# Two one-group shifts in the order of the expert selection of a two-block transformer kernel

**Profiler page.** How to read it: one execution, slowest core, us unless ns; L and a number is a source line. 1 busy time by engine, 2 the same in 40 slices (tenths; PEclk the granted TensorE clock), 3 DMA queues, 4 the chain that set the end, 5 groups by cost and what they waited for, 6 DMA issues and landing times. The chain is left out here.

```text
span 2395.3 us, 30455 instructions
## 1 busy us (share of the span) xinstructions
PE 2250.7 (94%) x11914; PEld 1929.4 (81%) x11914; DVE 1808.9 (76%) x3679; ACT 726.7 (30%) x966; POOL 644.4 (27%) x532
## 2 busy tenths in 40 slices
PE   8999999999999999999999999998566799999991
PEld 7888888889999999989888888887565566766661
DVE  8767687578999896664799976656799965766668
ACT  4345556534344434443111111111654200000000
POOL 0000000000000000000647556656100255666664
PEclk9999999999999999999999999999899999999996
DMA  6554454546844444564999999999410399999998
GB/s 225 193 177 175 161 174 158 196 174 196 244 159 176 159 168 149 189 251 176 355 357 376 392 367 414 414 413 411 165 51 27 113 414 415 413 414 414 415 412 322
DMA packets 128591, 633.09 MB, mean 264 GB/s; under 512 B 14656, under 2 KB 14656, under 8 KB 86080
## 3 DMA queue, kind: packets, MB, share of 16 engines
q1 hardware_dynamic: 48816, 346.64, 38.3%
q0 software_dynamic: 74736, 275.81, 30.1%
q10 hardware_dynamic: 4896, 8.70, 1.2%
HBM read 626.84 MB, written 4.26 MB: 263 GB/s over the span
## 5 line engine op out<-in xcount | busy, mean ns | idle before, releaser
L2124 DVE SCALAR_TENSOR_TENSOR scan_ws<-work,weight_raw,scan_ws 128x1024 f32<-128x1024 f32 x254 | 326.3, 1285 | 159.4 <-DMA work<-in_peer_v_rows,weight_raw 148.2
L991 PE MATMUL ps<-weight_raw,pairs 128*128 128x512 f32 x1024 | 440.9, 593 | 2.0 <-DMA weight_raw<-in_peer_v_dense 1.3
L949 PE MATMUL ps<-work,weight_raw 128*128 128x256 f32 x2048 | 442.5, 379 | 0.0
L949 PEld LDWEIGHTS ps<-work,weight_raw 128*128 128x128 f32 x2048 | 388.9, 190 | 52.7
L991 PEld LDWEIGHTS ps<-weight_raw,pairs 128*128 128x128 f32 x1024 | 303.6, 297 | 137.5 <-DMA weight_raw<-in_peer_v_dense 2.1
L568 POOL DMA_INDIRECT work<-in_peer_v_rows,weight_raw x256 | 308.4, 1205 | 382.5 <-PE ps L962 136.3
L1571 DVE TENSOR_TENSOR weight_low<-weight_raw,weight_high 128x2048 fp32r<-128x2048 f32 x145 | 331.8, 2288 | 102.1 <-ACT weight_high L1089 102.0
L2075 DVE SCALAR_TENSOR_TENSOR work<-work,scan_ws 128x1024 f32<-128x1024 f32 x216 | 261.1, 1225 | 131.3 <-DMA work<-in_peer_u_rows,weight_raw 121.3
L639 PE MATMUL ps<-operand_parts,weight_high 128*128 128x512 f32 x1456 | 354.8, 396 | 3.3 <-DVE slots L1557 1.2
L553 POOL DMA_INDIRECT work<-in_peer_u_rows,weight_raw x216 | 274.5, 1271 | 306.9 <-DVE work L2075 138.6
L639 PEld LDWEIGHTS ps<-operand_parts,weight_high 128*128 128x128 f32 x1456 | 268.8, 188 | 61.1 <-issue 7.5
(11 more groups left out here) (273 smaller groups left out, 2508.8 us busy)
## 6 DMA issues: line engine op xcount, KB each, us to landing
weight_raw<-in_w_in SPq DMA_DIRECT2D x120, 1024.0 KB, 4.8
weight_raw<-in_peer_u_dense SPq DMA_DIRECT2D x64, 1024.0 KB
weight_raw<-in_peer_v_dense SPq DMA_DIRECT2D x64, 1024.0 KB
weight_raw<-in_w_out SPq DMA_DIRECT2D x32, 1024.0 KB, 4.8
weight_raw<-in_peer_w_q SPq DMA_DIRECT2D x13, 1024.0 KB
weight_raw<-in_conv_w_out SPq DMA_DIRECT2D x8, 1024.0 KB, 4.8
weight_raw<-in_ssm_w_val SPq DMA_DIRECT2D x8, 1024.0 KB, 4.8
weight_raw<-in_ssm_w_gate SPq DMA_DIRECT2D x8, 1024.0 KB, 4.7
```

What stands on the lines that cost most here:

```text
L949: mm = nc.tensor.matmul(ps[:, 6 + s % 2, h * T:(h + 1) * T], w[:, h, k, :], gained_u[:, k, :], start=(k == 0), stop=(k == KU - 1))
L991: mm = nc.tensor.matmul(ps_v[:, t, c, :], pairs[:, i // QKEYS, t * P:(t + 1) * P, i % QKEYS], w[:, i % 2, c * 512:(c + 1) * 512], start=(i ...
L2124: v.scalar_tensor_tensor(out=y_tok[:, t, :], in0=rows[b], scalar=pick_w[:, g:g + 1], in1=y_tok[:, t, :], op0=ALU.mult, op1=ALU.add).then_i ...
```

**Timings so far.**

| | value |
|---|---|
| median of three runs | 2398.95 us |
| the profiled execution's own time | 2397.07 us |
| its span (from the first to the last record) | 2395.3 us |
| TensorE matmul busy | 2250.7 us (94%) |
| TensorE weight load busy | 1929.4 us (81%) |
| VectorE busy | 1808.9 us (76%) |
| ScalarE busy | 726.7 us (30%) |
| GpSimd busy | 644.4 us (27%) |
| mean rate of the DMA engines | 264 GB/s |

**Reference program.**

```python
q = (xb @ w_q).reshape(PEER_TOKEN_BLOCK, PEER_HEADS, 2, PEER_HALF)
s = jnp.einsum('thcd,hcnd->thcn', q, sub_keys)
s_top, i_top = lax.top_k(s, PEER_TOPK)
...
expert = jnp.take_along_axis(cand_idx, pos, axis=-1)   # first_key * 128 + second_key
gates = jax.nn.softmax(best, axis=-1)
u_sel = u_tab[expert]
v_sel = v_tab[expert]
act = jax.nn.gelu(jnp.einsum('td,thkd->thk', xb, u_sel))
return jnp.einsum('thk,thkd->td', gates * act, v_sel)
```

**Modification.** Four things move by one group in the loop over g.

- VectorE runs `choose(38+g)` behind `place(g)`, where it ran `choose(37+g)`.
- TensorE runs `turn_whole(1)` ahead of `place(28)` and no longer ahead of `place(27)`, and `turn_weights(1)` ahead of `place(31)` and no longer ahead of `place(30)`.
- ScalarE runs `dots_gelu(1)` ahead of `pair_out(28)`, where it was ahead of `pair_out(27)`.
- VectorE runs `sum_dots(1)` ahead of `place(28)` and `weigh(1)` ahead of `place(30)`, each one group later; `weights_out(1)` stays ahead of `place(31)`.

No instruction is added or removed, and no semaphore and no size changes. GpSimd's and SP's programs are the same.

```diff
@@ TensorE @@
             for g in range(GROUPS_T):
-                if g == GROUPS_T - HELD + 1:
+                if g == GROUPS_T - HELD + 2:
                     turn_whole(1)
-                elif g == GROUPS_T - 2:
+                elif g == GROUPS_T - 1:
                     turn_weights(1)
                 place(g)
                 if g + AHEAD < GROUPS_T:
@@ VectorE @@
             for g in range(GROUPS_T):
-                if g == GROUPS_T - HELD + 1:
+                if g == GROUPS_T - HELD + 2:
                     sum_dots(1)
-                elif g == GROUPS_T - 3:
+                elif g == GROUPS_T - 2:
                     weigh(1)
                 elif g == GROUPS_T - 1:
                     weights_out(1)
                 place(g)
-                if g > 0 and g - 1 + AHEAD < GROUPS_T:
-                    choose(GROUPS_T + g - 1 + AHEAD)
+                if g + AHEAD < GROUPS_T:
+                    choose(GROUPS_T + g + AHEAD)
```

**Forecast.** VectorE was taken to set the pace in the loop, ahead of a DMA-bound last stage. 93.3 - 1.7 - 0.5 + 1.4 = +92.5 us on 2397.07 us gave 2489 us, range 2452 to 2504.

**Effect.** Run time went up by 4.2%.

The changed kernel takes 2502.71 us (median of 4 runs, 2501.09 to 2510.18) against 2401.58 us for the kernel before (4 runs): 1.0424 times as long, with a 95% interval of 1.039 to 1.0459. That is 101 us by the medians.

A forecast was written before the change was run, and what follows sets the result against it.

The forecast's parts named there:

- The place of the loss: VectorE's 26 loop sums wait for TensorE, +93.3 us, and a microsecond added to the loop is one added to the span.
- The share of the low clock: In the loop, three quarters of the turns have TensorE at 0.50, giving 3.59 us a wait.
- signs of being wrong: L2084 shows no wait, the loop's clock sits at one level, or the last stage shortens by what the loop gained.
- low clock throughout: Rival: in the loop every 3.0 us idle ends TensorE's full clock, none wins it back; 2502 us, chance 0.12.
- The two prices of a wait: Each loop sum on VectorE waits 2.21 us at TensorE's full clock, 4.05 us at 0.50 throughout.
- The full-clock rival: Rival: bursts of 2.1 us keep TensorE at 2.4 GHz in the loop; +56.7 us, 2454 us, chance 0.17.
- The cover: In the loop before, one whole place on VectorE, 1.81 us, kept the choose products ready 0.70 us early.
- Edit 2: Later turn_whole(1), sum_dots(1), dots_gelu(1) and weigh(1): two groups hide VectorE's wait for the transpose, -0.5 us.
- the main edit: VectorE's sum choose(38+g) directly follows place(g), so the engines take turns; period 5.09 us at full clock instead of 2.88.
- Edit 3: turn_weights(1) before place(31) on TensorE: VectorE waits once for place(30) and the transpose, +1.4 us, up to 2.6.
- Not slower: Rival: TensorE runs the loop's choose products ahead of held place products, so sums don't wait; about 2396 us, chance 0.02.
- Off the path: Rival: slack in the last stage makes part of the loop's delay vanish; time anywhere between, chance 0.03.

The follow-up runs named there:

- e1: The changed kernel with VectorE's sums put back one place later, the other moves kept: 2404.4 us, ratio 1.0005 to the kernel before.
- e2: The kernel before with only VectorE's sums moved right behind place(g): 2506.59 us, ratio 1.0432.
- e3: The changed kernel with eight added 128x128 matmuls on TensorE behind each choose of the loop: 2464.11 us, ratio 1.0261 to the kernel before.
- e4: The changed kernel with TensorE's choose(38+g) moved ahead of its place(g): 2404.29 us, ratio 1.0007 to the kernel before.
- e6: The changed kernel with each loop sum in the middle of the next place on VectorE: 2478.97 us, ratio 1.0301 to the kernel before.
- e7: As e5, but GpSimd writes the second array of two of the four tokens of every place: 2385.27 us, ratio 0.9922 to the kernel before.
- e8: As e7, but GpSimd writes the second array of all four tokens: 2421.84 us, ratio 1.007 to the kernel before.
- e5: The kernel before with VectorE's sums moved as in the change, TensorE's choose ahead of its place, turn_whole(1) one place earlier on TensorE: 2401.06 us, ratio 0.9988.

**Why the prediction was right where it was, and where it missed.**

**The place of the loss: right.** The forecast put it in the 26 sums of the loop, passed on one for one to the end by a last stage that can't start earlier. The traces show 99.5 of 110.6 us there, the last stage unchanged, and e1 and e2 show that this edit alone makes it.

**The share of the low clock: missed.** The prediction took three quarters of the turns at 0.50, for "a long burst at the low level should win the full clock back now and then". It never did: 178 us at 0.50 with turns of 3.8 us of work and 3.0 us of idle, although some 3 us of nearly unbroken work had won it back in the kernel before. Why the bursts of 3.8 us did not, no run here shows. One of the prediction's own signs of being wrong, that the clock sits at one level, came up with this. The rival "low clock throughout" with its 2502 us is what happened, at a chance of 0.12, and the measured 2502.71 us lies inside the range by that rival's bound and 13.7 us over the point. That it meets 2502 so closely is luck in part: the forecasts were added to one execution of 2397.07 us, and the kernel before has a median of 2401.58. The growth is 101.1 us by the medians, where that rival had 104.5 and the point 92.5. In this term the 26 waits came to 103.2 us (26 x 3.97, start to start; the view of waits has 100.8) where 93.3 were forecast. By the Trainium skill, page "TensorE: Matmul & The Clock Gate", section "HAM oscillation — how this bites in real kernels", each burst starts at the slow clock in a loop whose bursts are parted by waits of some length, and the trace of the changed kernel agrees, with 0.50 from the first turn to the last. I should have weighed it more than the one idle of 2.16 us that stands against it.

**The two prices of a wait: right, each within 0.1 us.** At the low clock 4.05 us were forecast and 3.97 measured (6.85 us of the turn less 1.81 for `place` and 1.07 for the sum). At the full clock 2.21 were forecast. e3 shows 2.15 of idle and a turn of 5.12 us (1807.39 - 1802.27) against the forecast 5.09. The full-clock rival's 2454 us is answered by e3: it took 60.7 us more than the kernel before beside it (2464.11 for 2403.37), where the rival had 56.7. In its trace the loop's waits are some 2 us dearer than 57.5, with the first turns at 0.50, and the waits at the end some 2.5 us dearer than the rival's.

**The cover, put imprecisely.** The prediction named one whole `place` (1.81 us) as the cover of the 2.21 us, which by itself would leave 0.4 us open. Its own rows show 2.88 us between TensorE's release and the sum, since the sum of the group before stands there too; only the loop's first sum had the `place` alone and waited 1.7 us, at the low clock. The sum of the forecast doesn't hang on it.

**Edit 2, the later `turn_whole(1)`: wrong in sign.** I took -0.5 us, because "two groups stand between the last sum and the transpose's reader". They do, but TensorE's transpose moved behind `place(27)`, whose arrays VectorE writes directly ahead of the reader, so that the reader waits for TensorE's `place(27)` by the order itself. It waits 2.4 us where it waited 0.4, +2.0 us, and still 1.4 us at the full clock in e1. It is the same mistake of order in small that the main edit makes in large, and I had it before me.

**Edit 3, the later `turn_weights(1)`: mechanism right, size short.** 1.4 us forecast with 2.6 as the bound for the low clock, 2.3 measured.

**Sum.** With the measured terms: 103.2 - 1.7 + 2.0 + 2.3, and 0.6 us of other waits for `place` products, is 106.4 us of the 110.6 between the profiled executions; 3.8 of the rest lie ahead of the loop, which the change doesn't touch. (The prediction's loop of about 171 us counts 27 `place` where there are 26 up to the last sum; 177.8 were measured.)

**The rivals.** Not slower: fallen; TensorE never ran `choose` ahead of its `place`, and what that would have given is shown by e4, where the program says so. Off the path: fallen, the last stage takes 501.8 us against 501.5.

**What to carry to other kernels.**

When two engines hand groups to each other in a loop, look for what stands between the producer's last write and the reader's first read on the reader's own queue: here one sum and one `place`, 2.88 us, hid 2.21 us of TensorE's round trip, and with both taken out from between the engines took turns. If a reader is to come earlier, move the producer in its engine's order as well (e4). Price such a wait at TensorE's low clock too, because the waiting itself may bring the clock down; here some 43 of the 101 us of waits went with the low clock, when added matmuls brought the full one (e3), though the order was the better cure.

**What the runs showed of the hardware that I had not expected.**

- TensorE stayed at 0.50 for 178 us while it worked 3.8 of every 6.85 us. Eight added matmuls a turn (work of 3.9 of 5.1 us) brought 1.00 for the rest of the loop. With four the mean was 0.77, and with a shorter wait and no added work (e6) 0.61; in both the clock changed within the turns and was mostly 0.50 while `place` and `choose` ran, so that the waits shrank less than the means suggest.
- GpSimd took 0.68 us (median in e7, 0.60 in e8) for a compare of 128x128 float32 that takes VectorE 0.28 us, and 0.20 from one start to the next. With GpSimd at work beside it, the median of VectorE's first array stayed (335 ns in e7, 334 in e5), while the mean rose from 335 to 356 ns and the longest from 347 to 696.
